# Value pages six slots behind the key units in place of seven, and score sums in the second half of a slot

## What was changed

LAG goes from 7 to 6. The score sums of block b ("C") move from the first half of slot 4b + 6 to the second half of slot 4b + 5. There is one "O" slot fewer: the first of them now issues two fetches, and the parts of the output projection move one "O" index forward.

```diff
--- before.py
+++ after.py
@@ -1710,7 +1710,7 @@
     VC = VM * HD
     NU = 8 * NB_S
     NBLK = NU // 4
-    LAG = 7
+    LAG = 6
     NC_ = HEADS * SAMPLES
     steps = []
     for h in range(HEADS):
@@ -1749,14 +1749,14 @@
                     order.append(("T", k - 1))
                 if k % 4 == 0 and 4 <= k <= NU:
                     order.append(("D", k // 4 - 1))
-                if k % 4 == 2 and 6 <= k:
-                    order.append(("C", (k - 6) // 4)) if (k - 6) // 4 < NBLK else None
                 if k < 4:
                     order.append(("N", k))
                 if k >= LAG + 8 and (k - LAG) % 8 == 0:
                     order.append(("S", (k - LAG) // 8 - 1))
             elif k % 4 == 0 and 4 <= k <= NU:
                 order.append(("E", k // 4 - 1))
+            elif k % 4 == 1 and 5 <= k <= NU + 1:
+                order.append(("C", (k - 5) // 4))
             if share[k] == 3:
                 prompt_step(k)
             n = 2 * (k - LAG) + half
@@ -1835,12 +1835,13 @@
                             if n >= NV:
                                 sp.wait_ge(s["vdone"], n - NV + 1)
                                 begun.values(sp, n)
-                    if e[0] == "O" and e[1] <= SPLIT + len(out.early):
+                    if e[0] == "O" and e[1] < SPLIT + len(out.early):
                         if e[1] == 0:
                             sp.wait_ge(s["ktr"], PG * NU)
                             for n in range(2):
                                 sp.wait_ge(ys[n], 16 * 5)
-                        out.fetch_part(sp, e[1])
+                            out.fetch_part(sp, 0)
+                        out.fetch_part(sp, e[1] + 1)
 
             @block.gpsimd
             def _(gp):
@@ -2003,9 +2004,9 @@
                 for e in order:
                     if e[0] == "P":
                         step(e[1])
-                    if e[0] == "O" and e[1] >= 3:
+                    if e[0] == "O" and e[1] >= 2:
                         act.wait_ge(s["kr"], NU)
-                        out.high(act, e[1] - 1)
+                        out.high(act, e[1])
                     if e == ("N", 0):
                         act.wait_ge(s["nx"], 1)
                         act.activation(xn[:, :, :], xn[:, :, :], ACT.Exp).then_inc(s["ne"], 1)
@@ -2189,9 +2190,9 @@
                         sample_exponent(e[1])
                     if e[0] == "S":
                         sample_output(e[1])
-                    if e[0] == "O" and e[1] >= 3:
+                    if e[0] == "O" and e[1] >= 2:
                         dve.wait_ge(s["kr"], NU)
-                        out.low(dve, e[1] - 1)
+                        out.low(dve, e[1])
                     if e == ("P", NSTEP - 1):
                         output(NSTEP - 1)
                 dve.wait_ge(s["so"], NB_S)
```

## The computation

```python
def sb_block(q_blk, qpos_blk, k, v, kpos, bias):
    z = jnp.einsum('bqhd,bkhd->bhqk', q_blk, k) * (HEAD_DIM ** -0.5)
    z = z + bias[None, :, None, None]
    mask = kpos[None, :] < qpos_blk[:, None]
    log_beta = jax.nn.log_sigmoid(z)
    log_rem = jnp.where(mask, log_beta - z, 0.0)
    later = lax.cumsum(log_rem, axis=3, reverse=True) - log_rem
    a = jnp.where(mask, jnp.exp(log_beta + later), 0.0)
    return jnp.einsum('bhqk,bkhd->bqhd', a, v)
...
    br_p = stick_breaking(q_p, k_p, v_p, pos_p, pos_p, sb_bias[j])
    k_past = cache_sb_k[j][page_table].reshape(Bd, past, SB_HEADS, HEAD_DIM)
    v_past = cache_sb_v[j][page_table].reshape(Bd, past, SB_HEADS, HEAD_DIM)
...
    br_s = stick_breaking(q_s, k_all, v_all, pos_s, kpos_s, sb_bias[j])
...
    xp = xp + merge_out(br_p, gate_p, ...)
    xs = xs + merge_out(br_s, gate_s, ...)
```

## Where the time went without the edit

| | |
|---|---|
| median of 3 runs | 2544.2 us |
| the profiled execution's own time | 2542.5 us |
| its span in the profile | 2540.8 us |
| PE busy | 2345.0 us (92%) |
| DVE busy | 981.8 us (39%) |
| ACT busy | 849.2 us (33%) |
| POOL busy | 189.1 us (7%) |
| DMA | 423.65 MB, mean 167 GB/s |

### Profiler output for the unedited kernel

The page is one execution under the profiler, slowest core; times in us unless marked ns, Lnnn a source line. Parts: engine busy times, 40 slices in busy tenths (PEclk is TensorE's granted clock), DMA queues, the critical chain, the costliest instruction groups (busy, mean ns, idle before and its releaser), DMA issues. The chain is left out here.

```text
span 2540.8 us, 43352 instructions
## 1 busy us (share of the span) xinstructions
PE 2345.0 (92%) x17557; PEld 1969.0 (77%) x17557; DVE 981.8 (39%) x1493; ACT 849.2 (33%) x1682; POOL 189.1 (7%) x376
## 2 busy tenths in 40 slices
PE   4779999998799869999999989968999999998999
PEld 4679999897578669999999989856666666554787
DVE  5521332302531141112101211148888887874311
ACT  5421111112420042211221002135777777776200
POOL 0000000010100000000000112022121121110000
PEclk8889999998899969999999999888999999998999
DMA  5332011204343242134223112268999999996531
GB/s 183 124 105 86 25 62 53 86 33 132 110 158 100 75 143 97 71 127 135 94 101 122 59 39 92 84 199 286 383 393 401 398 399 388 395 349 254 178 95 55
DMA packets 202849, 423.65 MB, mean 167 GB/s; under 512 B 26053, under 2 KB 115761, under 8 KB 202633
## 3 DMA queue, kind: packets, MB, share of 16 engines
q1 hardware_dynamic: 192409, 385.02, 42.6%
q0 software_dynamic: 10240, 35.85, 3.7%
HBM read 359.20 MB, written 62.17 MB: 166 GB/s over the span
## 5 line engine op out<-in xcount | busy, mean ns | idle before, releaser
L1521 ACT ACTIVATE i_stage<-i_bank 128x352 f32<-128x352 f32 x108 | 50.0, 464 | 346.8 <-PE i_bank L82 346.8
L2092 DVE STREAM_TRANSPOSE ar_arena<-ar_arena 128x768 f32<-128x768 f32 x172 | 165.2, 966 | 1.1 <-DMA ar_arena<-in_cache_sb_k_dram 1.0
L2262 PEld LDWEIGHTS b_krow<-ar_arena,b_qd 128*32 128x32 f32 x3072 | 106.9, 111 | 72.9 <-issue 56.8
L2262 PE MATMUL b_krow<-ar_arena,b_qd 128*32 128x128 f32 x3072 | 140.1, 279 | 7.8 <-ACT b_kev L1970 7.3
L80 PE MATMUL i_bank<-h_hT_hi,h_w_hi 128*128 128x352 f32 x432 | 140.7, 326 | 2.3 <-PEq L75 2.3
L2209 PE MATMUL b_zbank<-bf_qh,bf_kh 128*128 128x512 f32 (+3 forms) x288 | 134.1, 549 | 8.5 <-PEq L75 8.5
L80 PE MATMUL i_bank<-h_hT_hi,i_w_hi 128*128 128x352 f32 x432 | 141.1, 327 | 0.0
L82 PE MATMUL i_bank<-h_hT_hi,i_w_lo 128*128 128x352 f32 x432 | 140.2, 324 | 0.0
L82 PE MATMUL i_bank<-h_hT_hi,h_w_lo 128*128 128x352 f32 x432 | 139.4, 323 | 0.0
L81 PE MATMUL i_bank<-h_hT_lo,i_w_hi 128*128 128x352 f32 x432 | 139.3, 322 | 0.0
L81 PE MATMUL i_bank<-h_hT_lo,h_w_hi 128*128 128x352 f32 x432 | 139.2, 322 | 0.0
(11 more groups left out here) (340 smaller groups left out, 5905.9 us busy)
## 6 DMA issues: line engine op xcount, KB each, us to landing
ar_arena<-in_cache_sb_k_dram SPq DMA_DIRECT2D x172, 384.0 KB, 8.8
bf_vpage<-in_cache_sb_v_dram SPq DMA_DIRECT2D x78, 768.0 KB, 9.5
b_vpage<-in_cache_sb_v_dram SPq DMA_DIRECT2D x50, 768.0 KB, 9.7
l_w<-in_cache_sb_k_dram SPq DMA_DIRECT2D x84, 384.0 KB, 8.5
ar_arena<-scratch_yT SPq DMA_DIRECT2D x14, 1024.0 KB, 6.6
l_w<-in_w_in_sb_dram SPq DMA_DIRECT2D x8, 1536.0 KB
i_w<-in_w_in_sb_dram SPq DMA_DIRECT2D x8, 1536.0 KB
l_w<-in_w_out_dram SPq DMA_DIRECT2D x20, 512.0 KB, 5.7
```

The costliest lines, as they stand in the source:

```text
L1521: act.activation(stage[:, b % 2, unit(n)], bank[(b % 2) * 3 + n][:, 0:TT], ACT.Silu if kind == "gate" else ACT.Copy).then_inc(s["evac"], 1)
L2092: dve.transpose(kt[u % 2][:, :, :, x * Q:(x + 1) * Q].rearrange("p h f j -> p (h f) j"), kraw[u % NK][:, x, :].rearrange("p (f j) -> p f j ...
L2262: ins = pe.matmul(krow[pair * CT:(pair + 1) * CT, 0:P], qd[:, i % 2, at:at + CT], kt[u % 2][:, h, f, :], start=odd == 0 and f == 0, stop=o ...
```

## On the chip

About level: a run takes 0.16% more time than it did.

The change makes the kernel slower: 2549.5 us (median of 20 runs, 2543.9 to 2554.5) against 2546.2 us for the kernel before in 20 runs beside them. The ratio is 1.0016, with a 95% interval from 1.0009 to 1.0023, so about 4 us. The prediction was 2544.5 us and no measurable change.

A forecast was written before the change was run, and what follows sets the result against it. TensorE was taken to bound the stage; -2.9 (page waits) - 0.5 (start slot) + 3.4 (last sum) + about 1 (first block) gave +1 us, perhaps a little less: 2544.5 us, no measurable change, range 2539.0 to 2550.0 us.

The forecast's parts named there:

- TensorE's own order bounds the stage: Whole stage: TensorE is busy 478.38 of 485 us in the long middle, 61.84 of 65 at the start; no matmul goes.
- the prompt steps and pages which move into the middle only move there: Middle: two prompt steps and two pages from the dropped slots find no idle time to fill, so that work only moves.
- the last sum, half a slot earlier, would wait some 4 us: Tail: reached near 2305.2, the last score sum waits about 4 us for GpSimd's running sums, 3.4 more than before.
- most of the 2.9 us of waits for value pages would be saved: Tail: DMA waits of 1.91 and 0.97 us mostly come back, with two pages (1.5 MB) fewer left there.
- nothing else in the tail would move: Tail: the sum's only terms there are page waits (-2.9 us) and the last score sum (+3.4 us).
- in the middle the sums keep some 3 us of distance to GpSimd: Middle slots of about 9.2 us: sums half a slot earlier stay some 3 us behind GpSimd, so nothing is lost.
- the start would lose 1 to 3 us at the first sum and gain 0.5 us: Start: short slots in the first block may lose 1 to 3 us; one dropped slot with idle TensorE gains about 0.5.

## Review

### Why the prediction was wrong

The change made the kernel slower by a ratio of 1.0016 (1.0009 to 1.0023), about 4 us; the forecast was a sum of about +1 us and no measurable change. The main cause is waiting in TensorE's order, which the change rearranges without taking anything off it: TensorE is busy 595.6 us in the stage before and 595.5 us after, and its waits there go from 19.6 to 24.2 us. Of this, 2.6 us come in the middle of the stage, where the prompt's steps now meet the samples' blocks at other places, and 1.9 us in the tail. There the last block's score sum is reached before GpSimd has its running sums and waits 3.5 us in place of 0.6; this hides the 2.9 us of waits for value pages and delays the steps behind it. With GpSimd's additions for that one block left out, the ratio was 1.0006 (0.9997 to 1.0015), an interval that still overlaps that of the change, and the tail took 2.6 us less. With the prompt steps put back where they were, leaving out the same additions took the ratio from 1.0024 (1.0014 to 1.0035) to 1.0003 (0.9995 to 1.0012), which is clear of the noise.

- That TensorE's own order bounds the stage, and that no matmul goes: right, by the equal busy times.
- That the prompt steps and pages which move into the middle only move there, since there was no idle time to fill: this is the step that failed, a term put at nothing. The middle's idle time grew from 6.4 to 9.0 us. The seventh slot has two prompt steps in place of one, and so all later steps stand one further against the blocks of the samples. VectorE, held for ScalarE's logarithm in a block's softplus (23.9 us in all, 20.2 before), then frees the value bank late just where a new chunk begins: waits ahead of the prompt's value products went from 1.2 to 5.3 us. With the steps of the first 64 slots put back, they were 1.1 us. That run took no less time (1.0024, 1.0014 to 1.0035): its spare step stood alone at the end, another wait grew, and its waits came to 24.3 us in all. So the middle's part of the loss is shown by its waits, not by a time.
- That the last sum, half a slot earlier, would wait some 4 us, 3.4 more than before: nearly right. It waited 0.77 us for the softplus and 2.73 us for GpSimd, 2.9 us more.
- That most of the 2.9 us of waits for value pages would be saved: they did go, to nothing, but not for the reason given, the two pages fewer in the tail. The size of this term was met by luck. Without GpSimd's last additions, with as few pages left, 3.25 us of waits for pages were there. TensorE simply came later to the pages; a wait was exchanged for a wait.
- That nothing else in the tail would move, the other term put at nothing: 1.9 us did. A wait of 1.61 us for VectorE appeared, behind its split of an output-projection weight (1.23 us, which itself waited 1.47 us for ScalarE), and a last wait for ScalarE's exponential went from 1.10 to 1.42 us. Without GpSimd's last additions the wait of 1.61 us was not there, so it follows from the late sum. VectorE's row ahead of it:
```profile
2335.08 1.23 DVE L1272 TENSOR_TENSOR ar_w_lo<-l_w,ar_w_hi 128x1024 fp32r<-128x1024 f32 x1 [1.47 <-ACT ar_w_hi L1262]
```
- That in the middle the sums keep some 3 us of distance to GpSimd: right in that they never waited there. The distance was 1.8 to 6.3 us, after 6.4 to 10.8 us before. With the softplus one prompt step later on VectorE they did wait, 5.6 us in all, and the ratio was 1.0027 (1.0018 to 1.0036).
- That the start would lose 1 to 3 us at the first sum and gain 0.5 us: it stayed at 8.6 us, and no run shows the 0.5 us. The first sum waited 1.0 us, and 0.88 us came ahead of a value product, but two waits of 1.33 and 0.43 us for ScalarE and VectorE went.

The sum, repaired by these measurements: -2.9 us for the pages, +2.9 us at the last sum, +1.9 us in the rest of the tail, 0 at the start and +2.6 us in the middle, +4.5 us of waits, where the stage measured +4.0 us. The forecast's own terms nearly cancelled, and it left out the two that did not.

Of the two halves of the change, moving the sums alone, with pages still seven slots behind, measured 1.0002 (0.9991 to 1.0013), though the last sum waited 3.1 us there too. In its profile the tail ran at a mean granted clock of 1.00, where it was 0.95 both before and after the change; the difference is by an estimate (5% of 34 us) worth 1.7 us, and it may be why that wait does not show in the time. The slots with pages one earlier, alone with the sums in their old place, were not tried. What stays open is how much of the 4 us is the middle's: every run that put the steps back also met a wait of 2.3 us in one block, with a slow clock behind it. With the sums moved alone the same block had a wait of 2.15 us, so this wait belongs to the sums' new place beside the old place of the steps.

### What to carry to other kernels

Where one engine's order interleaves two streams, shifting one stream by a step changes which instructions meet, and so can cost or save waits round after round, even if no instruction is added; look which step comes behind each blocking instruction, before and after, and compare. A wait that vanishes behind a new wait is no gain: before counting it, ask whether the engine would still come early to that place if the new one were taken away. And price a dependence in the stretch where the slots are shortest, which was the tail here, for its slack is least there.

### What the runs showed of the hardware

A wait of 2 to 3 us on TensorE, which is busy all around it, can cost more than itself. After the 2.73 us at the last sum the granted clock was 0.65 from 2321 to 2325 us, the mean of a part at 1.2 GHz and a part at the full 2.4 GHz, and eight page products took 1.51 us in place of 0.85. In the kernel before, the wait of 1.91 us for a value page was followed by a clock of 0.68, by chance over the same microseconds; so both tails had such a stretch, and in these two profiles it is no part of the difference. The two windows, before and then after:

```profile
2321.00:2325.00 4.00, 3.62 (x14) 1.78 (x14) 2.34 (x3) 3.40 (x6) 0.00 (x0) 0.68 1.06 379
2321.00:2325.00 4.00, 4.00 (x15) 1.21 (x15) 0.55 (x1) 1.76 (x4) 0.58 (x1) 0.65 1.09 368
```

After waits of 2.15 us, with the sums moved alone, and 2.27 us, with the prompt steps put back, the clock was 0.66 and 0.60 over the next 4 to 5 us. It is not so each time: with the sums moved alone, the same wait of 2.73 us in the tail was followed by 1.00 (2309 to 2313 us). After the three waits for pages of 0.93 to 1.25 us, in the run without the last additions, the clock stayed at 1.00 too.
